# Head norm of the latent layers: x to the power of minus one half on GpSimd (Pool) in place of logarithm and exponent on ScalarE, and the context keys' transposition four steps later

### What does this kernel compute?

```python
def rms_norm(x, g):
    xf = x.astype(jnp.float32)
    y = xf * lax.rsqrt(jnp.mean(xf * xf, axis=-1, keepdims=True) + EPS)
    return (y * g.astype(jnp.float32)).astype(x.dtype)

def diff_attention(q, k, v, lam):
...
        s = jnp.einsum('bqhcd,bkhcd->bhcqk', qblk, k).astype(jnp.float32) * scale
        p = jax.nn.softmax(s, axis=-1)
        w = p[:, :, 0] - lam * p[:, :, 1]
        return jnp.einsum('bhqk,bkhd->bqhd', w.astype(v.dtype), v)
...
        k_all = jnp.concatenate([apply_rope(ka, cos_a, sin_a),
                                 kc_a.reshape(b, n_ctx, A_HEADS, 2, A_QK_DIM)], axis=1)
        v_all = jnp.concatenate([va, vc_a], axis=1)
        oa = diff_attention(apply_rope(qa, cos_a, sin_a), k_all, v_all, lam)
...
    oa = (rms_norm(oa, diff_g) * (1.0 - lam_init)).reshape(b, s, A_WIDTH)
```

### What was edited?

In the latent layers ACT's logarithm and exponent per block (64 pairs in all: 16 blocks, 4 layers) are gone. Pool does two instructions in their place, an addition of EPS and a `tensor_tensor` with `ALU.pow` against a tile of minus one half, each over 128x4 f32; the 1/128 of the mean goes into DVE's squaring. Pool waits for the sums before it, so its program is interleaved: each weight load that waits long is preceded by the powers whose turn comes ahead of it. DVE now waits for Pool's semaphore. Apart from that, "ck" goes from step 18+10 to step 18+14 of the 72 of a head. The prompts keep ACT's pair.

```diff
--- before.py
+++ after.py
@@ -358,7 +358,7 @@
                 parts = [(u,) + p for u in units for p in ([(0, 1, 1)] if b == 0 and u[0] == "v" else self.parts_of(u))]
                 for place, part in zip(places, parts):
                     at.setdefault(base + 18 * b + place, []).append(part)
-            at.setdefault(base + 18 + 10, []).append((("ck", h, 0), 0, 1, 1))
+            at.setdefault(base + 18 + 14, []).append((("ck", h, 0), 0, 1, 1))
             return at
 
         def place_mods(units, base):
@@ -1300,9 +1300,6 @@
 
 
 def act_end_of_layer(M, act, lay, after):
-    for u in lay.tail:
-        if u[0] == "rstd":
-            act_head_rstd(M, act, lay, u[1], u[2])
     M.act_wrote.here(("end", (lay.tag, "att")))
     final = not isinstance(after, Layer)
     tag = after if final else after.tag
@@ -1504,7 +1501,7 @@
             act_unit(M, act, lay, u)
         if not lay.sample and s.i and lay.steps[s.i - 1].last and lay.steps[s.i - 1].h < 4:
             act_divide(M, act, lay, lay.steps[s.i - 1])
-        for u in s.rstd:
+        for u in ([] if lay.sample else s.rstd):
             act_head_rstd(M, act, lay, u[1], u[2])
         if s.i >= lay.ahead:
             for u in lay.steps[s.i - lay.ahead].units:
@@ -1857,7 +1854,10 @@
         dve_norm(M, dve, lay.next, M.norm_bufs(False, False), b, h, 1)
     elif kind == "rstd":
         n = lay.jobno[(h, b)]
-        dve.wait_ge(M.act_wrote, M.act_wrote.at((g, "rs", h, b)))
+        if lay.sample:
+            dve.wait_ge(M.pool_wrote, M.pool_wrote.at((g, "rs", h, b)))
+        else:
+            dve.wait_ge(M.act_wrote, M.act_wrote.at((g, "rs", h, b)))
         dve_tt(M, dve, (g, "obf", h, b), bufs["obh"].rearrange("p (a b) -> p a b", a=4),
                bufs["U"][n % lay.nu][:, 0:4, 0:128], bufs["rs"][n % lay.nu].unsqueeze(2).broadcast_to([128, 4, 128]), ALU.mult)
     elif kind == "ta":
@@ -1948,12 +1948,14 @@
                     ALU.mult, ALU.add)
     elif piece == "square":
 
-        dve.wait_ge(M.act_wrote, M.act_wrote.at((g, "rs") + list(lay.jobno)[lay.jobno[job] - lay.nu]))
-        if lay.sample:
+        if not lay.sample:
+            dve.wait_ge(M.act_wrote, M.act_wrote.at((g, "rs") + list(lay.jobno)[lay.jobno[job] - lay.nu]))
+        else:
+            dve.wait_ge(M.pool_wrote, M.pool_wrote.at((g, "rs") + list(lay.jobno)[lay.jobno[job] - lay.nu]))
             dve.wait_ge(M.psum_full, M.psum_full.at((g, "tb", 0, lay.nblk - 1)))
         for qt in range(4):
             dve.wait_ge(M.dve_wrote, M.dve_wrote.at((g, "o", job, qt)))
-            dve.e.scalar_tensor_tensor(out=bufs["squares"][:, qt * 128:(qt + 1) * 128], in0=U[:, qt, 0:128], scalar=1.0,
+            dve.e.scalar_tensor_tensor(out=bufs["squares"][:, qt * 128:(qt + 1) * 128], in0=U[:, qt, 0:128], scalar=1.0 / 128 if lay.sample else 1.0,
                                        in1=U[:, qt, 0:128], op0=ALU.mult, op1=ALU.mult, accum_out=ss[:, qt:qt + 1]).then_inc(
                                            M.dve_wrote.up((g, "ss") + job), 1)
     else:
@@ -2166,6 +2168,22 @@
                 pool.e.dma_start(out=bufs["V1b"][:, lay.ntile + t, :, 0:64],
                                  in_=cv[l, rows, :].rearrange("p (a b) -> p a b", a=2)).then_inc(M.ctxv_loaded[s].up((g, h)), 16)
 
+    def powers(lay, until):
+
+        bufs = M.path_bufs(lay)
+        g = lay.tag
+        for (h, qb), n in lay.jobno.items():
+            if h < SIDE and (h, qb) not in raised and nw + 18 * (4 * h + qb) + 27 < until:
+                raised.append((h, qb))
+                pool.wait_ge(M.dve_wrote, M.dve_wrote.at((g, "ss", h, qb)))
+                h0, qb0 = list(lay.jobno)[n - lay.nu]
+                pool.wait_ge(M.dve_wrote, M.dve_wrote.at((g, "obf", h0, qb0)))
+                pool.e.tensor_scalar(out=bufs["rs"][0], in0=bufs["ss"][0], scalar1=EPS, scalar2=None,
+                                     op0=ALU.add).then_inc(M.pool_wrote.up((g, "mean", h, qb)), 1)
+                pool.wait_ge(M.pool_wrote, M.pool_wrote.at((g, "mean", h, qb)))
+                pool.e.tensor_tensor(out=bufs["rs"][0], in0=bufs["rs"][0], in1=M.mhalf, op=ALU.pow).then_inc(
+                    M.pool_wrote.up((g, "rs", h, qb)), 1)
+
     def cuts(lay):
 
         for s in lay.steps:
@@ -2179,6 +2197,7 @@
                                          base=0, channel_multiplier=sign).then_inc(
                                              M.pool_wrote.up((lay.tag, "cut", s.i)), 1)
 
+    pool.e.memset(M.mhalf, -0.5).then_inc(M.pool_wrote.up("mhalf"), 1)
     M.next_load = M.ring_from = 0
     weights(4, (2, 3, 4, 5))
     slots[2:6] = [("end", ("p", name)) for name in ("load", "load", "begin", "begin")]
@@ -2204,17 +2223,26 @@
             context(lay, 0)
             weights(ada)
             cuts(lay)
+            raised = []
             weights(1)
             pool.wait_ge(M.psum_full, M.psum_full.at((g, "PV", nw - 1)))
             pool.wait_ge(M.dve_wrote, M.dve_wrote.at((g, "ones", 1)))
             context(lay, 1)
-            weights(ada + 1)
-            pool.wait_ge(M.psum_full, M.psum_full.at((g, "PV", nw + nd - 1)))
-            context(lay, 2)
-            weights(ada + 1)
-            pool.wait_ge(M.psum_full, M.psum_full.at((g, "PV", nw + 2 * nd - 1)))
-            context(lay, 3)
-            weights(1 * ada + len(lay.mods[4:]) + 2)
+            weights(ada)
+            powers(lay, nw + 64)
+            weights(1)
+            for h in range(2, 4):
+                powers(lay, nw + nd * (h - 1))
+                pool.wait_ge(M.psum_full, M.psum_full.at((g, "PV", nw + (h - 1) * nd - 1)))
+                context(lay, h)
+                weights(ada)
+                if h == 2:
+                    powers(lay, nw + nd + 64)
+                    weights(1)
+            for at in ((208, 216, 233, 251, 269, 277)[0:2 + len(lay.mods[4:])] if ada else (136, 208)):
+                powers(lay, nw + at)
+                weights(1)
+            powers(lay, 10 ** 6)
 
 
 
@@ -2372,6 +2400,7 @@
         M.LAM = sb("LAM", [128, NL], F32)
         M.DG = sb("DG", [128, NL], F32)
         M.NLAM = sb("NLAM", [128, NL], F32)
+        M.mhalf = sb("mhalf", [128, 4], F32)
         M.early = sb("early", [128, 1], F32)
         M.sc_bf = sb("sc_bf", [128, 8, 2], BF16)
         M.modraw = sb("modraw", [128, 2, 24], F32)
```

### Where does the old version spend its time?

The page is one execution under the profiler, slowest core; times in us unless marked ns, Lnnn a source line. Parts: engine busy times, 40 slices in busy tenths (PEclk is TensorE's granted clock), DMA queues, the critical chain, the costliest instruction groups (busy, mean ns, idle before and its releaser), DMA issues.

```text
span 3207.3 us, 70774 instructions; the slowest of 8 cores (3196.5 to 3207.3 us)
## 1 busy us (share of the span) xinstructions
PE 2936.0 (92%) x26768; PEld 1759.8 (55%) x26768; DVE 1617.7 (50%) x4057; ACT 2014.5 (63%) x2675; POOL 329.9 (10%) x512
## 2 busy tenths in 40 slices
PE   5989999998999999989999998999998879899896
PEld 3545666544566654456666454566655645556463
DVE  3355664534556545355564626555455443635445
ACT  3547888552788875268889435888845544546453
POOL 0122000001300000130000012100001111010100
PEclk8999999999999999999999999999999989999998
DMA  9512222325222122411223240211026847564451
GB/s 189 104 17 26 26 26 41 55 36 77 26 27 26 28 35 34 73 23 18 27 26 54 42 71 3 23 13 16 15 80 133 119 59 101 80 81 87 44 99 55
DMA packets 285354, 169.83 MB, mean 53 GB/s; under 512 B 168544, under 2 KB 276320, under 8 KB 282976
## 3 DMA queue, kind: packets, MB, share of 16 engines
q0 software_dynamic: 228544, 99.11, 26.1%
q1 hardware_dynamic: 56480, 66.20, 6.7%
HBM read 230.81 MB, written 33.55 MB: 82 GB/s over the span
## 4 chain that ended last, share of the span: by engine, by line
PE 72%; ACT 9%; DVE 8%; issue 6%; DMA 3%; POOL 1%; SPq 0%; another core or an unknown queue 0%; DVEq 0%; ACTq 0%; POOLq 0%
PE ps L641 34%; PE ps L1019 16%; PE ps L905 10%; PE ps L982 10%; ACT arena L1163 7%; DVE arena L1582 2%; DVE arena L1595 2%; DMA arena<-dfts 1%; DVE mixT L1582 1%; ACT arena L1167 1%; POOL arena L2178 1%; DVE xT L1582 1%; DMA wblk<-w_in 1%; PE ps L701 1%; PE ps L946 1%
## 5 line engine op out<-in xcount | busy, mean ns | idle before, releaser
L1163 ACT ACTIVATE arena<-ps 128x1024 bf16<-128x1024 f32 (+2 forms) x1430 | 1371.7, 1020 | 333.4 <-PE ps L982 277.3
L1019 PE MATMUL ps<-arena 128*128 128x129 bf16 (+1 forms) x11232 | 806.8, 219 | 48.5 <-ACT arena L1163 19.9
L1019 PEld LDWEIGHTS ps<-arena 128*128 128x128 bf16 x11232 | 616.9, 98 | 339.2 <-issue 336.3
L982 PE MATMUL ps<-arena 64*128 64x512 bf16 (+3 forms) x3168 | 513.1, 362 | 55.9 <-ACT arena L1163 28.2
L1582 DVE TENSOR_TENSOR arena<-arena 128x512 f32<-128x512 bf16 (+2 forms) x594 | 408.6, 691 | 108.4 <-ACT arena L1163 61.3
L905 PE MATMUL ps<-hT,wblk 128*128 128x512 bf16 x1536 | 392.6, 386 | 0.0
L1595 DVE COPY arena<-ps 128x387 f32<-128x387 f32 (+4 forms) x344 | 157.5, 500 | 362.5 <-PE ps L1019 327.7
L641 PE MATMUL ps<-hT,wblk 128*128 128x512 bf16 x1280 | 287.9, 387 | 25.2 <-DMA wblk<-w_in 14.9
L982 PEld LDWEIGHTS ps<-arena 64*128 64x128 bf16 x3168 | 144.8, 93 | 289.1 <-issue 212.7
L641 PE MATMUL ps<-wblk,hT 128*128 128x128 bf16 (+1 forms) x3584 | 281.1, 235 | 5.9 <-DVE arena L1939 3.5
L1595 DVE CAST arena<-ps 128x512 bf16<-128x512 f32 x176 | 121.4, 690 | 299.4 <-PE ps L905 179.9
(11 more groups left out here) (136 smaller groups left out, 2528.0 us busy)
## 6 DMA issues: line engine op xcount, KB each, us to landing
wblk<-w_ada POOLq DMA_DIRECT2D x20, 1024.0 KB, 9.1
wblk<-w_in POOLq DMA_DIRECT2D x76, 256.0 KB, 6.6
arena<-dfts SPq DMA_DIRECT2D x16, 1024.0 KB, 7.1
wblk<-w_in POOLq DMA_DIRECT2D x12, 1024.0 KB, 10.5
wblk<-w_out POOLq DMA_DIRECT2D x10, 1024.0 KB, 8.5
arena<-xs SPq DMA_DIRECT2D x16, 512.0 KB, 10.8
mixT<-w_in POOLq DMA_DIRECT2D x20, 256.0 KB, 6.2
ys<-arena SPq DMA_DIRECT2D x8, 512.0 KB, 8.3
```

The costliest lines, as they stand in the source:

```text
L982: mm = pe.e.matmul(out=M.psum.ap[:, b0 + lane, col:col + n * 128], lhsT=KT[rows, j * 128:(j + 1) * 128], rhs=QT[rows, s.q0 + qt0 * 128:s.q ...
L1019: mm = pe.e.matmul(out=acc, lhsT=et[:, lane, col + t * 128:col + (t + 1) * 128], rhs=vv, start=bank not in begun, stop=s.last, skip_group_ ...
L1163: return act.e.activation(**kw).then_inc(M.act_wrote.up(name), 1)
```

### What were the times without the change?

| | |
|---|---|
| median of 3 runs | 3212.88 us |
| the profiled execution | 3208.29 us, span of its slowest core 3207.3 us |
| spans of the 8 cores | 3196.5 to 3207.3 us |
| granted TensorE clock, mean | 0.971 to 0.974 |
| busy: PE / ACT / DVE / Pool | 2936.0 / 2014.5 / 1617.7 / 329.9 us |
| the chain that ended last | PE 72%, ACT 9%, DVE 8%, issue 6%, DMA 3%, Pool 1% |
| DMA mean | 53 GB/s |

### What was expected?

TensorE was taken to bound the first three heads, ScalarE and TensorE almost together the last, so only TensorE's waits counted: 3213 - 10 - 10 = 3193 us, 8 times in 10 between 3182 and 3206 us; within 2%: 0.97.

### Faster or slower?

Run time went down by 1.1%.

| | before | after |
|---|---|---|
| median | 3212.88 us | 3176.45 us |
| ratio on the same chip, 95% interval | | 0.9886, 0.9864 to 0.9909 |
| profiled execution, span of its slowest core | 3208.29, 3207.3 us | 3177.77, 3176.7 us |
| mean granted clock of the cores | 0.971 to 0.974 | 0.967 to 0.973 |

The interval of the ratio stands for a gain of 29 to 44 us. In some executions of most kernels one die, at times both, ran at a lower clock; they are left out of all ratios here.

A forecast was written before the change was run, and what follows sets the result against it.

The forecast's parts named there:

- context keys' turn: Transposition of the next head's context keys, moved to step 32: nearly all of 12 TensorE waits, 11.2 us, saved; -10 us.
- The power: ScalarE's pair between two exponents: 64 TensorE waits of about 0.2 us, 13 us, some moving elsewhere; -10 us.
- The cut for "another wait": In the attention, some of the 13 us of TensorE's waits at ScalarE's pairs will only move to another wait; -10 us counted.
- Pool's time: Two small Pool instructions estimated at 1 us; VectorE wanted the result 1.8 us after ScalarE could begin, so that fits.
- the rival named: Power slow on Pool, say 3 us; VectorE stands about 1 us in 64 blocks, shared bank's copies behind; no separate chance.
- the weight loads behind the powers: On Pool, the weight loads queued behind the two small instructions keep their slots' waits; no size given.

### Why was the prediction wrong?

**The main cause of the measured 36.4 us.** The change gives TensorE back two kinds of waits in the latent attention. The larger one is ScalarE's time: its logarithm and exponent over 128x4 stood between two exponents of the attention and delayed the scores behind them. With a pair of the same size put back on ScalarE into a tile that nobody reads, and Pool still doing the real work, the heads' steps took 322.67 us a layer (by the starts of their exponents) instead of 317.48 us, 20.8 us over four layers. The smaller one is the context keys' turn, the transposition of the next head's context keys four steps later: that kernel and the one before differ by 3.08 us a layer, 12.3 us in all, and the turn moved alone gave a ratio of 0.9963, 12 us. Together they are 33.1 us; the last 3 us of the 36.4 us no run locates, and the ratio's interval (29 to 44 us) is wider than they are.

**Direction and mechanism: right.** The forecast of a gain by these two routes, each through TensorE's waits, held.

**The context keys' turn, forecast at 10 us from 12 waits of 0.9 us: 12 to 14 us alone.** The 11.2 us in the list of waits are gone and nothing new stands in their place; discounting them was not needed.

**The power, forecast at 10 us: 20.8. This step failed.** It took the 0.21 us that TensorE was shown idle behind one pair, times 64 (13 us), and cut that again for what might move to another wait. A pair in the attention costs 0.35 us on average (20.8 / 60; the last pair of each layer falls behind the steps). Three things were missing.

- The one row did not stand for all. TensorE was idle 0.21 us at a pair in the first three heads and 0.34 us in the last; the list of waits lost 14.9 us in 60 waits, 0.25 us each.
- The idle row is only part of the cost. At one pair, from one projection matmul to the next, it was 2.80 us before and 2.41 us after, 0.39 us, of which 0.18 us stood as busy time, because the wait splits the scores of two steps into two rows of 0.39 us where one of 0.60 us would do. 20 pairs cost as much as this one; at the 24 where no projection follows, part of it is made good and 0.24 us stay.
- In the last head ScalarE itself sets the pace, with its exponents 0.96 us apart on average. Their interval was 1.38 us at the pair and is 0.90 us now, and 0.41 us of these 0.48 us stayed as gain (1.64 us a layer for 4 pairs).

**The cut for "another wait" had something in it, but not in this kernel.** With the power moved alone and the keys left in their old turn, the waits for their copy grew from 11.2 to 15.4 us, and the steps gained 16.6 us instead of 20.8. The second edit takes that wait away. Alone the two edits gave 13.6 and 16.6 us in the steps, together 33.1 us: 3 us more than their sum, where the forecast added the two.

**Pool's time, estimated at 1 us and counted as fitting: the size 0.27 us short, and the margin nearly missed.** Pool takes 0.23 + 1.04 = 1.27 us. In the second and third of a head's four blocks, in the first three heads, it is done 0.34 us before VectorE wants the result. In the last head it does not fit: VectorE stands still about 1.7 us in each of 16 blocks, and nothing is lost by it. With two more powers, 2.1 us, the kernel took 1.0018 of the time of before, 42 us worse than the change (38 us by the steps). So the rival named, a slow power that makes VectorE stand still with the shared bank behind it, is a real mechanism of this kernel, and did not act only because the power was fast enough. It reaches fewer blocks than the 64 that its about 3265 us counted (the terms add up to 3267): the loss sits in two blocks of each of three heads. The forecast that the weight loads behind the powers keep their time held: TensorE's waits for them were 14.9 us in 3 waits before and 2.7 us in 3 after.

**The range, 3182 to 3206 us.** With the pair priced by the interval between equal instructions (0.35 us x 60 = 21 us) and the keys at their full 11 us, the sum would have been 3213 - 32 = 3181 us. The 4 us that are left to 3176.45 us are 1 us of the keys' turn and the 3 us that no run locates.

### What carries over to other kernels?

Price a small instruction on a feeding engine by the interval between two equal instructions of the bottleneck engine, with it and without it in the same loop, and not by the idle time shown: here 0.39 us against 0.21 us. Do so at every kind of place in the loop and as far as the next steps, since some give part of it back: the same pair cost 0.24, 0.39 or 0.41 us. Where the feeding engine sets the pace itself, nearly its whole held time counts (0.41 of 0.48 us). When work moves to an engine with room, ask for the margin until its result is wanted (here 0.34 us) and for what waits behind the engine that wants it (in the last head nothing did, and 1.7 us of standing still cost nothing), and look at what the faster bottleneck will now reach too early, since a gain can be swallowed by the next fixed wait until that one is moved too.

### What did the runs show of the hardware?

- A dependent pair of 128x4 instructions on ScalarE, 0.20 us each, held it 0.43 us between two 128x1024 exponents when the first one did not wait for the exponent ahead, and 0.63 us when it did: exponents that are recorded as 1.02 us start 0.92 us apart (1.35 and 1.55 us with the pair). The wait for the engine's own last instruction cost about 0.2 us here; over 60 such waits the heads' steps took 12.6 us more.
- Pool's power over 128x4 f32 takes 1.04 us, its addition over the same shape 0.23 us, and its cut over 128x256 bf16 0.49 us: the power over 4 elements a partition took twice as long as the cut over 256. No run varied the size for one function.
- A run of four score matmuls that is cut in two by a wait shows 0.18 us more busy time for the same work (0.39 + 0.39 against 0.60 us).
